# Routing the first token tile inside the merge stage, and eight key page buffers, in a hybrid decoder layer

**Profiler page.** How to read it: one execution, slowest core, us unless ns; L and a number is a source line. 1 busy time by engine, 2 the same in 40 slices (tenths; PEclk the granted TensorE clock), 3 DMA queues, 4 the chain that set the end, 5 groups by cost and what they waited for, 6 DMA issues and landing times. The chain is left out here.

```text
span 5258.6 us, 61057 instructions
## 1 busy us (share of the span) xinstructions
PE 3984.0 (76%) x24165; PEld 3204.5 (61%) x24165; DVE 3327.4 (63%) x4454; ACT 933.3 (18%) x1274; POOL 1476.5 (28%) x1641
## 2 busy tenths in 40 slices
PE   8999999999968887999998999999999700000000
PEld 7999999999955666997896555555555400000000
DVE  2323333343336666334445977879788799999998
ACT  2222232232222233223341000000000000000000
POOL 0000000000044441000010222222222377777774
PEclk9999999999978888999999999999999855555555
DMA  4332332333269996326566999999999999999998
GB/s 158 115 129 96 104 111 96 109 101 104 80 235 353 346 356 248 110 102 219 165 222 222 418 421 418 396 418 421 421 420 421 394 403 410 409 410 410 409 410 330
DMA packets 339992, 1462.12 MB, mean 278 GB/s; under 512 B 87268, under 2 KB 116356, under 8 KB 199928
## 3 DMA queue, kind: packets, MB, share of 16 engines
q0 software_dynamic: 175328, 995.65, 46.9%
q1 hardware_dynamic: 133608, 430.42, 22.9%
q10 hardware_dynamic: 30768, 32.11, 1.8%
HBM read 1362.71 MB, written 94.75 MB: 277 GB/s over the span
## 5 line engine op out<-in xcount | busy, mean ns | idle before, releaser
L2242 DVE SCALAR_TENSOR_TENSOR i_acc<-i_row,i_cf,i_acc 128x2048 f32<-128x2048 f32 x571 | 1344.8, 2355 | 156.7 <-DMA i_row<-in_expert_v,i_ei 120.4
L2049 PE MATMUL i_p_h<-i_xT,i_ut 128*128 128x384 f32 x4096 | 1322.0, 486 | 0.0
L2049 PEld LDWEIGHTS i_p_h<-i_xT,i_ut 128*128 128x128 f32 x4096 | 778.8, 190 | 540.8 <-DMA i_xT<-tmp_x1T 0.3
L2358 POOL DMA_INDIRECT i_row<-in_expert_v,i_ei x576 | 545.9, 948 | 635.5 <-DVE i_acc L2242 511.2
L265 PE MATMUL a_acc<-a_xh,a_wh 128*128 128x288 f32 x3104 | 672.4, 298 | 18.5 <-DVE a_xl L491 13.4
L265 PE MATMUL a_acc<-a_xh,a_wl 128*128 128x288 f32 x3104 | 665.6, 296 | 0.0
L265 PE MATMUL a_acc<-a_xl,a_wh 128*128 128x288 f32 x3104 | 665.0, 296 | 0.0
L265 PEld LDWEIGHTS a_acc<-a_xh,a_wh 128*128 128x128 f32 x3104 | 499.7, 189 | 30.0 <-issue 27.8
L2233 DVE CUSTOM_DVE_ANT_0 i_row<-i_row,i_acc 128x2048 f32<-128x2048 f32 x192 | 433.7, 2286 | 126.0 <-DMA i_row<-in_expert_u,i_ei 124.1
L265 PEld LDWEIGHTS a_acc<-a_xl,a_wh 128*128 128x128 f32 x3104 | 500.8, 189 | 0.0
L265 PEld LDWEIGHTS a_acc<-a_xh,a_wl 128*128 128x128 f32 x3104 | 500.8, 189 | 0.0
(11 more groups left out here) (314 smaller groups left out, 5337.8 us busy)
## 6 DMA issues: line engine op xcount, KB each, us to landing
i_ut<-in_u_tiles SPq DMA_DIRECT2D x128, 1024.0 KB, 9.6
a_w<-in_w_in SPq DMA_DIRECT2D x97, 1024.0 KB, 4.9
f_w<-in_w_out SPq DMA_DIRECT2D x32, 1024.0 KB, 5.1
f_w<-in_w_query SPq DMA_DIRECT2D x32, 1024.0 KB, 5.2
tmp_Ha<-i_ho ACTq DMA_DIRECT2D x128, 192.0 KB, 9.2
tmp_uT<-a_out POOLq DMA_DIRECT2D x65, 288.0 KB, 2.4
f_w<-in_w_bs SPq DMA_DIRECT2D x16, 1024.0 KB, 4.8
tmp_xcT<-f_cv POOLq DMA_DIRECT2D x32, 288.0 KB, 4.3
```

The source lines that it names most:

```text
L2049: last = nc.tensor.matmul(p_h[:, e % 2, 0:ND], ut[:, e % RU, k * P:(k + 1) * P], xT[:, k, :], start=(k == 0), stop=(k == KT - 1))
L2242: v.scalar_tensor_tensor(acc, row[:, m % R, :], cf[:, j, k:k + 1], acc, ALU.mult, ALU.add).then_inc(row_used, 1)
L2358: pool.indirect_dma_start(row[:, m % R, :], None, table, bass.IndirectOffsetOnAxis(index, axis=0)).then_inc(row_in[m % R], 16)
```

**Old kernel.**

| | before |
|---|---|
| median of 3 runs | 5273.61 us |
| the profiled execution, its span | 5260.49 us, 5258.6 us |
| busy: PE, DVE, ACT, POOL | 76%, 63%, 18%, 28% |
| dense products (L2049), PE busy | 1322.0 us |
| stores of the dense results, issue to landing, median | 9.2 us |
| TensorE's (PEld) idle time that key pages ended | 36.7 us, 27 times |
| TensorE's (PE) idle time that key pages ended | 28.9 us, 25 times |
| chain that ended last: DMA, DVE, POOL | 22%, 14%, 6% |

**Computes.**

```python
u = x @ w_in                              # q, k, v, forget, z, xBC, dt, two gates
a = fox_attention(...)                    # prompt; samples also read 8 x 16 cached pages of K, V, log f
m = mamba2(...)                           # scan by chunks, gated, normed
x1 = LN1(alpha*x + (sig(ga)*(a@w_ba) + sig(gs)*(m@w_bs)) @ w_out)
# PEER(x1), 8 heads, product keys
q = (x1 @ w_query).reshape(tn, 8, 2, 128)
s = einsum('thkd,hknd->thkn', q, sub_keys)          # 16 x 128 scores of a token
top_s, top_i = top_k(s, 16)
cand_s = top_s[:,:,0,:,None] + top_s[:,:,1,None,:]  # 256 candidates of a head
best_s, best_j = top_k(cand_s, 16)
experts = take(top_i[:,:,0]*128 + top_i[:,:,1], best_j)   # 128 experts of a token
gates = softmax(best_s)
act = gelu(einsum('thkd,td->thk', expert_u[experts], x1))
y = LN2(alpha*x1 + einsum('thk,thkd->td', gates*act, expert_v[experts]))
```

**Patch.** The ring of key pages has 8 places in place of 6, and the log forget values, which had a tile of their own, now lie in the last two of them; the pages that follow there in the first round wait until the forget sums are done. Scores, top-16 and expert numbers of token tile 0 are computed in the merge stage: TensorE makes one score product after each query product from the third to the 18th, ScalarE copies them in two halves, VectorE does the routing in 18 parts after the weight splits of items 14 to 31. Expert numbers and gate logits go to the expert stage in two tiles that outlive the stages. There GpSimd gathers the first rows without waiting for the routing, and SyncE loads the residual first and the keys later.

```diff
-    RK, RV = 6, 8
+    RK, RV = 8, 8
...
-        lf = sb("e_lf", [P, PAGES * PAGE])
...
         kr = sb("e_kr", [P, RK, DA])
+        lf = kr[:, RK - 2:RK, :].rearrange("p a n -> p (a n)")
...
                     if n >= RK:
                         pool.wait_ge(k_used, n - RK + 1)
+                    elif n == RK - 2:
+                        pool.wait_ge(rev_out, 1)
...
+        ROUTE_AT = {14: (0,), 16: (1,), 17: (2,), 18: (3,), 19: (4,), 20: (5,), 21: (6,), 22: (7,), 23: (8,), 24: (9,), 25: (10,),
+                    26: (11,), 27: (12,), 28: (13, 14), 29: (15,), 30: (16,), 31: (17,)}
...
+                    if i == Q1 + RW - 1:
+                        sp.dma_start(sk[:, :, :], io["keysT"]).then_inc(sk_in, 16)
+                        sp.dma_start(iota[:, :], io["iota16"]).then_inc(sk_in, 16)
...
+                def scores(m):
+                    pe.wait_ge(q_out, m + 1)
+                    if m == 0:
+                        pe.wait_ge(sk_in, 32)
+                    if m == 8:
+                        pe.wait_ge(s_copied, 1)
+                    nc.tensor.matmul(acc[:, 4 + m // 4 % 2, m % 4 * NK:(m % 4 + 1) * NK], qo[:, m % 4, 0:P], sk[:, m, :],
+                                     start=True, stop=True).then_inc(scored, 1)
...
                         query(i)
+                        if 2 <= i - Q1 < NTL + 2:
+                            scores(i - Q1 - 2)
...
+                def copy_scores(half):
+                    act.wait_ge(scored, 8 * half + 8)
+                    nc.scalar.copy(s1[:, 8 * half:8 * half + 8, :].rearrange("p a b -> p (a b)"),
+                                   acc[:, 4:6, :].rearrange("p a n -> p (a n)")).then_inc(s_copied, 1)
...
+                    if i in (Q1 + 10, Q1 + 18):
+                        copy_scores((i - Q1 - 10) // 8)
...
+                def route(part):
...
+                    if part in (0, 3):
+                        half = part // 3
+                        dve.wait_ge(s_copied, half + 1)
+                        best8(narrow, 8 * half, 8 * half + 8, tv, 0)
+                        where8(narrow, 8 * half, 8 * half + 8, tv, ti, 0)
...
+                    if part == 17:
+                        v.scalar_tensor_tensor(ef[:, :], ex[:, 0, :], float(NK), ex[:, 1, :], ALU.mult, ALU.add)
+                        dve.drain()
+                        v.tensor_copy(ei0[:, :], ef[:, :])
+                        dve.drain()
...
+                    for part in ROUTE_AT.get(i - Q1, ()):
+                        route(part)
...
-                for half in range(2):
-                    ks = slice(8 * half, 8 * half + 8)
-                    sp.dma_start(qt[:, ks, :], dr["qT"][ks, :, 0:P].rearrange("k p n -> p k n")).then_inc(q_first[half], 16)
-                    sp.dma_start(sk[:, ks, :], io["keysT"][:, ks, :]).then_inc(q_first[half], 16)
+                sp.dma_start(x1[:, 0, :], dr["x1"][0:P, :]).then_inc(x1_in[0], 16)
...
-                sp.dma_start(x1[:, 0, :], dr["x1"][0:P, :]).then_inc(x1_in[0], 16)
+                sp.dma_start(sk[:, :, :], io["keysT"]).then_inc(sk_in, 16)
...
-                scores(0)
...
-                copy_scores(0)
...
-                for part in range(6):
-                    route(0, part)
                 residual(0, 16)
...
-                pool.wait_ge(routed, 1)
                 for k in range(PICKS):
-                    gather(k, io["expert_u"], ei[:, 0, k:k + 1])
+                    gather(k, io["expert_u"], ei0[:, k:k + 1])
```

More of the change, by code:

```diff
@@ L821, in mamba_and_samples @@
         v_new_in = tl.sem("e_v_new_in")
-        lf_in = tl.sem("e_lf_in")
-        k_in = [tl.sem(f"e_k_in{s}") for s in range(RK)]
-        v_in = [tl.sem(f"e_v_in{s}") for s in range(RV)]
+        lf_in = tl.pool_sem("e_lf_in")
+        k_in = [tl.pool_sem(f"e_k_in{s}") for s in range(RK)]
+        v_in = [tl.pool_sem(f"e_v_in{s}") for s in range(RV)]
         q_out = tl.sem("e_q_out")
@@ L1364, in _, with front @@
                         new_scores(g + 1)
-def front(nc, tl, io, dr):
+def front(nc, tl, io, dr, ei0, gt0):
     NTL = D // P
@@ L1387, in front @@
         xa, = over(("f_xa", [P, KA, T]))
-        qo, = over(("f_qo", [P, 4, NX1]))
+        qo, sk, s1, tv, ti, tf, bv, bi, ba, bf, ex, ef, iota = over(
+            ("f_qo", [P, 4, NX1]), ("f_sk", [P, 2 * PH, NK]), ("f_s1", [P, 2 * PH, NK]), ("f_tv", [P, 2 * PH, TOPK]),
+            ("f_ti", [P, 2 * PH, TOPK], U32), ("f_tf", [P, 2 * PH, TOPK]), ("f_bv", [P, PH, TOPK]), ("f_bi", [P, PH, TOPK], U32),
+            ("f_ba", [P, PH, TOPK], U32), ("f_bf", [P, PH, TOPK]), ("f_ex", [P, 2, PICKS]), ("f_ef", [P, PICKS]), ("f_iota", [P, TOPK]))
         mixH, = over(("f_mixH", [P, KT, T], F32R))
@@ L1442, in front @@
         q_out = tl.sem("f_q_out")
+        sk_in = tl.sem("f_sk_in")
+        scored = tl.sem("f_scored")
+        s_copied = tl.sem("f_s_copied")
         q_stored = [tl.pool_sem(f"f_q_stored{k}") for k in range(4)]
@@ L1661, in copy_query @@
                         act.wait_ge(q_stored[m % 4], 16 * (m // 4))
+                        act.wait_ge(scored, min(m - 3, NTL))
                     nc.scalar.copy(qo[:, m % 4, 0:hi - lo], acc[:, m % 4, 0:hi - lo]).then_inc(q_out, 1)
+                def copy_scores(half):
+                    act.wait_ge(scored, 8 * half + 8)
+                    nc.scalar.copy(s1[:, 8 * half:8 * half + 8, :].rearrange("p a b -> p (a b)"),
+                                   acc[:, 4:6, :].rearrange("p a n -> p (a n)")).then_inc(s_copied, 1)
                 split_xa(0)
@@ L1798, in x1_lo, with best8, where8, strike8 @@
                                     ALU.subtract).then_inc(x1_split, 1)
+                def route(part):
+                    four = [P, PH, TOPK, TOPK]
+                    eq = s1[:, :, :].rearrange("p (h k) (a b) -> p h (k a) b", k=2, b=TOPK)
+                    narrow = lambda i: s1[:, i, :]
+                    wide = lambda i: s1[:, 2 * i:2 * i + 2, :].rearrange("p a b -> p (a b)")
+                    def best8(src, lo, hi, vals, at):
+                        for i in range(lo, hi):
+                            v.max(vals[:, i, at:at + 8], src(i))
+                        dve.drain()
+                    def where8(src, lo, hi, vals, idx, at):
+                        for i in range(lo, hi):
+                            v.max_index(idx[:, i, at:at + 8], vals[:, i, at:at + 8], src(i))
+                        dve.drain()
+                    def strike8(src, lo, hi, vals):
+                        for i in range(lo, hi):
+                            v.match_replace(src(i), vals[:, i, 0:8], src(i), LOW)
+                        dve.drain()
+                    if part in (0, 3):
[3 more added lines that the diff above has]
+                        where8(narrow, 8 * half, 8 * half + 8, tv, ti, 0)
+                    if part in (1, 4):
+                        half = part // 4
+                        strike8(narrow, 8 * half, 8 * half + 8, tv)
+                        best8(narrow, 8 * half, 8 * half + 8, tv, 8)
+                    if part in (2, 5):
+                        half = part // 5
+                        where8(narrow, 8 * half, 8 * half + 8, tv, ti, 8)
+                    if part == 5:
+                        v.tensor_copy(tf[:, :, :], ti[:, :, :])
+                    if part == 6:
+                        halved = tv[:, :, :].rearrange("p (h k) a -> p h k a", k=2)
+                        v.tensor_tensor(eq, halved[:, :, 0, :].unsqueeze(3).to_broadcast(four),
+                                        halved[:, :, 1, :].unsqueeze(2).to_broadcast(four), ALU.add)
+                        dve.drain()
+                    if part == 7:
+                        best8(wide, 0, 4, bv, 0)
+                        where8(wide, 0, 4, bv, bi, 0)
+                    if part == 8:
+                        strike8(wide, 0, 4, bv)
+                        best8(wide, 0, 4, bv, 8)
+                    if part == 9:
+                        where8(wide, 0, 4, bv, bi, 8)
+                        best8(wide, 4, 8, bv, 0)
+                    if part == 10:
+                        where8(wide, 4, 8, bv, bi, 0)
+                        strike8(wide, 4, 8, bv)
+                    if part == 11:
+                        best8(wide, 4, 8, bv, 8)
+                        where8(wide, 4, 8, bv, bi, 8)
+                        v.tensor_tensor(gt0[:, :].rearrange("p (h k) -> p h k", h=PH), bv[:, :, :],
+                                        bv[:, :, 0:1].to_broadcast([P, PH, TOPK]), ALU.subtract)
+                    if part in (12, 15):
+                        if part == 12:
+                            v.tensor_scalar(ba[:, :, :], bi[:, :, :], 4, None, ALU.logical_shift_right)
+                        else:
+                            v.tensor_scalar(ba[:, :, :], bi[:, :, :], 15, None, ALU.bitwise_and)
+                        dve.drain()
+                        v.tensor_copy(bf[:, :, :], ba[:, :, :])
+                        dve.drain()
```

(48 more changed lines are left out.)

**After the run.** Run time went up by 0.74%.

| | before | after |
|---|---|---|
| median | 5273.61 us (5 runs, 5259.35 to 5284.23) | 5311.6 us (5 runs, 5306.32 to 5313.24) |
| ratio | | 1.0074, 95% interval 1.0059 to 1.009 |
| profiled execution, its span | 5260.49 us, 5258.6 us | 5306.32 us, 5304.7 us |
| last query product copied by ScalarE | 2809.2 us | 2826.2 us |
| SyncE's first load of the expert stage | 2816.35 us | 2833.36 us |

The kernel is slower, by 38 us between the medians. The profiled execution of before was among its fastest, so the two profiles lie 46 us apart. The dense products last as long as before (1331.2 us from the first copy to the last in both); they begin later. Their beginning is 17.0 us late when the expert stage starts, and 47.8 us late when the first result is copied: 30.8 us are lost between the two.

The account below looks back on a forecast made before the run. The end was taken to move only as far as the dense products (1322.0 us of TensorE work) begin earlier, with key pages adding a gain: 5273.6 - 3 (seam) - 12 (key pages) = about 5258 us, range 5230 to 5280.

Parts of the forecast that it names:

- net: 3 us gained: Merge-to-expert seam: score products leave, the same products join the merge stage, gathers share the DMA; dense products begin 3 us earlier.
- the removed score products (about 8 us): Merge-to-expert seam: the first token tile's scores and copies leave it, about 8 us.
- the added ones (4 us): Merge stage: the same score products, some 4 us, go into a stretch where TensorE is busy 245.00 of 245 us.
- That last term: Start of the expert stage: eight row gathers now share the DMA with the dense operands; no size of its own given.
- this way to a slower end: Expert stage start: early gathers hold up first dense operands and token columns some 20 us, about 5292 us; slower: chance 0.11.
- the 70 us of routing that leave the expert stage: Between first tile's score products and first row: some 70 us of routing move under the query products, not expected at the end.
- some 3 us of slack: At the picks: dense products stored by about 4182 us, picks begin at 4184.86, so gathers running ahead would only wait.
- 12 us from two more key page buffers: Second stage, 1540 to 2010 us: pages can come earlier, a third of the idle DMA time taken as gain, 12 us.
- 33 us of idle DMA: Between 1540 and 2010 us: DMA engines already busy 0.93 of the time, so at most 33 us idle.
- 36.7 us of waits for key pages: Second stage: TensorE waits 36.7 us in all for key pages.

**Why the prediction was wrong.**

I forecast 5258 us, a gain; the kernel took 5311.6 us, 38 us more than before.

**The main cause: the early gathers delayed the dense products, and the end follows the dense products.** With the routing done beforehand, GpSimd issued row gathers of 1 MB each, eight at once and eight more within 33 us, while the first operands of the dense products were loading. In the profile the token columns, TensorE's other operand beside the weights, then took up to 47.4 us from issue to landing, in place of 10.1 to 14.4 us. The first dense result came 55.5 us after the stage's first load (2888.9 - 2833.36) in place of 24.75 us (2841.1 - 2816.35). These 30.8 us went through 1331.2 us of dense products unchanged and came out at the picks. With the gathers held until five dense tiles were done, the otherwise unchanged kernel took 5276.94 us: 34.7 us of the loss were gone, and the first dense result came 22.8 us after the first load.

**The step that failed: "net: 3 us gained" at the seam between merge and expert stage.** I set the removed score products (about 8 us) against the added ones (4 us), which leaves about 1 us for eight gathers beside the loads. That last term was the failure: 30.8 us were lost. I did name this way to a slower end, but with 20 us, and without saying how the 20 us were worked out (added to 5273.6 us they make 5294, not the 5292 that I wrote). The shares of the DMA show the size. Between 2850 and 2883 us GpSimd's queue moved 11.03 MB and SyncE's 2.55 MB, 334 and 77 GB/s: the loads that TensorE waited for got less than a fifth. The term of 8 us was too large as well: with the gathers held, the first dense result came only 1.9 us sooner after the stage's first load than before (22.8 in place of 24.75 us), since TensorE then waited 16.86 us for the token columns. The added score products were sized well: the query products took 207.8 us from the first copy to the last (2618.4 to 2826.2) in place of 204.2 us.

**Right in its outcome, and only partly by its reason: the 70 us of routing that leave the expert stage bring nothing at its end.** I said that GpSimd, 70 us ahead, would only wait for the last dense result, with some 3 us of slack. It did wait: 8.28 us stand before the first pick, and the kernel with its gathers held, which started them 60 us later, was the faster one. But GpSimd was not ahead any more. After the first eight rows VectorE stood still for 95.24 us, because the next tile's scores come only after eight dense tiles, and these were late. GpSimd came to its last gather before the picks 1388.2 us after the stage's first load, in place of 1367.3 us before; it waited there because the dense results were later still. With the gathers held it came there after 1364.4 us and did not wait. That this part of the forecast came out was in part luck.

**Wrong: 12 us from two more key page buffers.** I read 33 us of idle DMA and 36.7 us of waits for key pages (the idle time of TensorE's weight loads; that of its products was 28.9 us) as time that the stage could win. The products' waits did go, to 6.5 us with the key part alone, but that kernel took 5279.3 us, a ratio of 1.001 (0.9999 to 1.0021). TensorE met its next wait instead: for VectorE's decay matrices 36.7 us in place of 16.0 and 22.5 us in two profiles of before. Between 1540 and 2010 us it was idle 65.9 of 470 us in all, and 71.8 and 74.6 us in those two profiles. The granted clock between 1540 and 2010 was 0.81 to 0.83 in the four profiles with eight buffers and 0.86 to 0.88 in the three with six. Whether the clock or the waits cost the last microseconds, and whether the small loss is real, stays open.

**The sum.** Between medians, 34.7 us are the gathers at the seam. The key part cost 5.4 us when alone, uncertain by about as much. That leaves nothing measurable for the score products' move, which cost 3.6 us in the merge stage and saved 1.9 us in the expert stage. The 13.5 us by which the second stage ended later in the first pair of profiles are no measure of the eight buffers: with the routing change alone and six buffers it ended as late (2058.9 us) in the one profile taken.

**What to carry to other kernels.**

Before crediting a head start, follow it to the next point where its engine must wait for another, and ask there which of the two ends last; here two such points, the next tile's scores and the picks, both hung on TensorE. An engine that becomes free early also starts its transfers early: look at what is loading at that moment for the engine that does set the end, and let the early one wait until those loads are through. Here waiting for the token columns alone gave back 20.7 us, and waiting for five dense tiles 34.7 us. A load in short pieces lost most here beside a gather of long ones; whether longer pieces for the token columns would do without the wait was not tried. A wait that a larger buffer removes counts only if the engine's next wait isn't right behind it.

**What the runs showed of the hardware.**

With row gathers on GpSimd's queue (q0) and loads on SyncE's queue (q1) at once, the two moved nearly the same number of packets, not of bytes. The profile counts a packet for each piece: 8192 bytes for a row of the gathers, 1536 bytes (384 columns) in the loads of the token columns; 222 packets below 512 bytes, of both queues, are in the counts too. Between 2850 and 2883 us of the whole change (packets, MB, share of 16 engines):

```profile
q0 software_dynamic: 1521, 11.03, 81.5%
q1 hardware_dynamic: 1524, 2.55, 20.6%
```

The kernel whose gathers were held until the token columns had landed shows two other sizes beside the same gathers. Between 2866 and 2873 us SyncE's queue loaded weights and keys, in pieces of 8192 bytes, and the two moved 1.43 and 1.34 MB. Between 2890 and 2910 us it loaded the samples' query columns, in pieces of 256 bytes, and was left with 0.27 MB in 20 us, some 13 GB/s. This load stood in SyncE's order just before the two whose issue took 44.15 us:

```profile
q0 software_dynamic: 191, 1.43, 48.8%
q1 hardware_dynamic: 184, 1.34, 45.6%
...
q0 software_dynamic: 1039, 7.59, 91.6%
q1 hardware_dynamic: 1041, 0.27, 6.0%
```

So in these stretches, with work waiting on both, the queues took turns by packets, and the length of a load's pieces set its share of the bytes. The Trainium skill, page "DMA: Bandwidth & Descriptors", section "Queues, rings and completion order", says that each DMA engine goes round the queues that have work for it, one packet at a time. The trace agrees, with 1521 and 1524 packets; that the packets which the profile counts are the page's packets, no run here shows.
